# mLSTM scan: limits and arguments prepared two items ahead, three weight buffers, and the copy of the products behind the exponentials

### What is the reference?

```python
cum = jnp.cumsum(lf, axis=-1)
dmat = cum[..., :, None] - cum[..., None, :] + li[..., None, :]
dmat = jnp.where(causal, dmat, -jnp.inf)
...
m_t = jnp.maximum(m_inter, dmat.max(-1))
w = jnp.exp(dmat - m_t[..., None]) * jnp.einsum('bhtd,bhsd->bhts', qc, kc)
...
num = a_inter[..., None] * jnp.einsum('bhtd,bhde->bhte', qc, c_st) + jnp.einsum('bhts,bhse->bhte', w, vc)
den = a_inter * jnp.einsum('bhtd,bhd->bht', qc, n_st) + w.sum(-1)
h = num / jnp.maximum(jnp.abs(den), jnp.exp(-m_t))[..., None]
```

### What does the change do?

In PE's order the spreading of the limits is parted from the products and done two items ahead (`spread(n + 2)`), the products stay one ahead. ACT copies the limits of n+2 at the head of a step, then takes the exponentials of n+1, and copies the products of n+1 after them instead of before. DVE forms the arguments of n+2 at the end of step n. `w_all` and `w_lat` get a third buffer, and the waits on their last readers go back three items instead of two; `big` keeps two buffers. Outside the stage, the tile `cat`, which gathers the mixer's outputs, is no longer allocated and takes the place of the input tile `h` of the same size.

```diff
@@ -1515,7 +1515,7 @@
         out = st.ps("out", [P, 2, 2, 512])
 
         qk_sb = st.sb("qk_sb", [P, 3, 512])
-        w_all, w_lat = st.sb("w_all", [P, 2, 2, 2 * T]), st.sb("w_lat", [P, 2, 2, T])
+        w_all, w_lat = st.sb("w_all", [P, 3, 2, 2 * T]), st.sb("w_lat", [P, 3, 2, T])
         big = st.sb("big", [P, 2, 2 * T])
         share = st.sb("share", [P, 2, 2, 2])
         s_one, s_qk, s_qk_out, s_row, s_big, s_arg, s_exp, s_w, s_num, s_div, s_out = (
@@ -1523,16 +1523,19 @@
         items = [(h, d) for h in range(H) for d in range(2)]
         EXPS, TILES = 6, 2 * NT
         live = lambda n: 0 <= n < len(items)
-        steps = range(-1, len(items) + 1)
+        steps = range(-2, len(items) + 1)
         sums = lambda n: out[:, n % 2, :, 0:2 * (P + 1)].rearrange("p b (i e) -> p b i e", e=P + 1)
         with nc.Block() as block:
             @block.tensor
             def _(pe):
-                def prepare(n):
+                def spread(n):
                     h, d = items[n]
                     if n >= 1:
                         pe.wait_ge(s_big, n)
                     nc.tensor.matmul(row[:], select[:, h, :], rows[d][0][:], start=True, stop=True).then_inc(s_row, 1)
+
+                def queries(n):
+                    h, d = items[n]
                     if d == 0:
                         if h:
                             pe.wait_ge(s_qk_out, h)
@@ -1544,7 +1547,7 @@
                         ins.then_inc(s_qk, 1)
 
                 def weigh(n):
-                    h, b = items[n][0], n % 2
+                    h, b = items[n][0], n % 3
                     if n == 0:
                         pe.wait_ge(s_one, 1)
                     if n >= 2:
@@ -1561,7 +1564,7 @@
                     ins.then_inc(s_num, 1)
 
                 for n in steps:
-                    for work, item in ((prepare, n + 1), (weigh, n)):
+                    for work, item in ((spread, n + 2), (queries, n + 1), (weigh, n)):
                         if live(item):
                             work(item)
 
@@ -1571,15 +1574,15 @@
                 nc.vector.memset(ones, 1.0).then_inc(s_one, 1)
 
                 def arguments(n):
-                    d, b = items[n][1], n % 2
+                    d, b = items[n][1], n % 3
                     dve.wait_ge(s_big, n + 1)
-                    if n >= 2:
-                        dve.wait_ge(s_num, n - 1)
-                    nc.vector.tensor_tensor(w_all[:, b, :, 0:T], masks[:, d], over(big[:, b, 0:T], 2), ALU.subtract).then_inc(s_arg, 1)
-                    nc.vector.tensor_tensor(w_lat[:, b], masks[:, d], over(big[:, b, T:], 2), ALU.subtract).then_inc(s_arg, 1)
+                    if n >= 3:
+                        dve.wait_ge(s_num, n - 2)
+                    nc.vector.tensor_tensor(w_all[:, b, :, 0:T], masks[:, d], over(big[:, n % 2, 0:T], 2), ALU.subtract).then_inc(s_arg, 1)
+                    nc.vector.tensor_tensor(w_lat[:, b], masks[:, d], over(big[:, n % 2, T:], 2), ALU.subtract).then_inc(s_arg, 1)
 
                 def weights(n):
-                    h, b = items[n][0], n % 2
+                    h, b = items[n][0], n % 3
                     dve.wait_ge(s_exp, EXPS * (n + 1))
                     dve.wait_ge(s_qk_out, h + 1)
                     nc.vector.tensor_tensor(w_all[:, b], qk_sb[:, 0:2, :], w_all[:, b], ALU.mult).then_inc(s_w, 1)
@@ -1607,19 +1610,21 @@
                     ins.then_inc(s_out, 1)
 
                 for n in steps:
-                    for work, item in ((weights, n), (divide, n - 1), (arguments, n + 1)):
+                    for work, item in ((weights, n), (divide, n - 1), (arguments, n + 2)):
                         if live(item):
                             work(item)
 
             @block.scalar
             def _(act):
-                def copies(n):
-                    (h, d), b = items[n], n % 2
+                def limits(n):
                     act.wait_ge(s_row, n + 1)
                     if n >= 2:
                         act.wait_ge(s_arg, 2 * n - 2)
                         act.wait_ge(s_exp, EXPS * (n - 1))
-                    nc.scalar.activation(big[:, b], row[:], ACT.Copy).then_inc(s_big, 1)
+                    nc.scalar.activation(big[:, n % 2], row[:], ACT.Copy).then_inc(s_big, 1)
+
+                def products_out(n):
+                    h, d = items[n]
                     if d == 0:
                         act.wait_ge(s_qk, h + 1)
                         if h:
@@ -1628,20 +1633,20 @@
 
                 def exponentials(n):
                     h, d = items[n]
-                    b = n % 2
+                    b = n % 3
                     u = lambda s: u_cols[:, s, d, h:h + 1]
                     act.wait_ge(s_big, n + 1)
-                    if n >= 2:
-                        act.wait_ge(s_num, n - 1)
+                    if n >= 3:
+                        act.wait_ge(s_num, n - 2)
                     for s in range(2):
-                        nc.scalar.activation(w_all[:, b, s, T:], big[:, b, T:], ACT.Exp, bias=u(s), scale=-1.0).then_inc(s_exp, 1)
+                        nc.scalar.activation(w_all[:, b, s, T:], big[:, n % 2, T:], ACT.Exp, bias=u(s), scale=-1.0).then_inc(s_exp, 1)
                     act.wait_ge(s_arg, 2 * n + 2)
                     for s in range(2):
                         nc.scalar.activation(w_all[:, b, s, 0:T], w_all[:, b, s, 0:T], ACT.Exp, bias=u(s)).then_inc(s_exp, 1)
                         nc.scalar.activation(w_lat[:, b, s, :], w_lat[:, b, s, :], ACT.Exp, bias=u(s + 2)).then_inc(s_exp, 1)
 
                 for n in steps:
-                    for work, item in ((copies, n + 1), (exponentials, n + 1)):
+                    for work, item in ((limits, n + 2), (exponentials, n + 1), (products_out, n + 1)):
                         if live(item):
                             work(item)
 
@@ -2292,7 +2297,7 @@
 
     lat = slice(T, 2 * T)
     with Stage(nc, "mixab") as mix:
-        cat = mix.sb("cat", [P, KD, 2 * T])
+        cat = h
         qk = mix.sb("qk", [P, GQA + 1, 2 * T])
         v = mix.sb("v", [P, 2 * NT, H * (P + 1) + P])
         perm, tables, mask = mix.sb("perm", [P, P]), mix.sb("tables", [P, 2, T]), mix.sb("mask", [P, NT, 2 * T])
```

### What does the profiler show before the change?

The page is one execution under the profiler, slowest core; times in us unless marked ns, Lnnn a source line. Parts: engine busy times, 40 slices in busy tenths (PEclk is TensorE's granted clock), DMA queues, the critical chain, the costliest instruction groups (busy, mean ns, idle before and its releaser), DMA issues. The chain is left out here.

```text
span 3993.6 us, 35812 instructions
## 1 busy us (share of the span) xinstructions
PE 3000.2 (75%) x11908; PEld 1808.5 (45%) x11908; DVE 2292.4 (57%) x4958; ACT 1007.4 (25%) x2387; POOL 971.0 (24%) x874
## 2 busy tenths in 40 slices
PE   6768978988768787887777777777695655777776
PEld 1758967956556552332322322322373652223222
DVE  4567857863354586446655755555426578555554
ACT  1335415413243321111111111111233231111112
POOL 0000000000000214444544544444000034444441
PEclk9879979999888899999999999999897878999999
DMA  7515725652001229999999999999320128999995
GB/s 302 191 40 189 247 94 181 233 197 93 27 1 43 79 100 414 423 422 422 421 421 421 419 421 421 422 421 421 136 85 0 64 74 354 421 421 421 422 421 241
DMA packets 171076, 1053.02 MB, mean 264 GB/s; under 512 B 18845, under 2 KB 22685, under 8 KB 64049
## 3 DMA queue, kind: packets, MB, share of 16 engines
q0 software_dynamic: 119808, 838.91, 51.1%
q1 hardware_dynamic: 51120, 212.35, 14.8%
HBM read 1050.14 MB, written 1.05 MB: 263 GB/s over the span
## 5 line engine op out<-in xcount | busy, mean ns | idle before, releaser
L2084 PE MATMUL peer_fetch_summed<-peer_fetch_raw,peer_fetch_diag 128*128 128x512 f32 x3072 | 1438.6, 614 | 507.5 <-ACT peer_fetch_diag L2023 507.1
L1980 DVE CUSTOM_DVE_ANT_0 peer_fetch_raw<-peer_fetch_raw,peer_rows 128x1024 f32<-128x1024 f32 x768 | 939.7, 1225 | 853.1 <-DMA peer_fetch_raw<-in_peer_uv,peer_fetch_experts 852.5
L2084 PEld LDWEIGHTS peer_fetch_summed<-peer_fetch_raw,peer_fetch_diag 128*128 128x128 f32 x3072 | 564.9, 193 | 1371.8 <-ACT peer_fetch_diag L2023 782.3
L1902 POOL DMA_INDIRECT peer_fetch_raw<-in_peer_uv,peer_fetch_experts x768 | 859.5, 1119 | 1182.9 <-PE peer_fetch_summed L2084 1052.5
L2014 ACT ACTIVATE peer_fetch_gelu<-peer_fetch_score 128x2 f32<-128x2 f32 x384 | 78.1, 203 | 1629.5 <-DVE peer_fetch_score L1980 1629.5
L2023 ACT ACTIVATE peer_fetch_diag<-all_constants,peer_fetch_gelu 128x128 f32<-128x128 f32 x768 | 260.0, 386 | 0.6 <-issue 0.2
L1823 POOL TENSOR_TENSOR peer_keys_lo<-peer_pick_wq_raw,peer_keys_hi 128x256 fp32r<-128x256 f32 x8 | 5.6, 726 | 953.8 <-ACT peer_keys_hi L1797 953.8
L131 PE MATMUL ffn_up_acc<-first_h_hi,ffn_up_hi 128*128 128x256 f32 x704 | 198.9, 283 | 29.0 <-DVE ffn_up_lo L920 28.9
L131 PE MATMUL ffn_up_acc<-first_h_lo,ffn_up_hi 128*128 128x256 f32 x704 | 198.5, 282 | 0.0
L131 PE MATMUL ffn_up_acc<-first_h_hi,ffn_up_lo 128*128 128x256 f32 x704 | 198.3, 282 | 0.0
L131 PEld LDWEIGHTS ffn_up_acc<-first_h_hi,ffn_up_hi 128*128 128x128 f32 x704 | 134.0, 190 | 29.9 <-issue 29.7
(11 more groups left out here) (549 smaller groups left out, 4801.4 us busy)
## 6 DMA issues: line engine op xcount, KB each, us to landing
in_up_raw<-in_w_up SPq DMA_DIRECT2D x88, 512.0 KB, 4.3
mod_weights<-in_ada_w SPq DMA_DIRECT2D x24, 1024.0 KB, 7.4
first_h<-in_ada_w POOLq DMA_DIRECT2D x48, 512.0 KB, 5.3
peer_fetch_next_raw<-in_w_mod SPq DMA_DIRECT2D x24, 1024.0 KB, 9.0
ffn_down_raw<-in_w_down SPq DMA_DIRECT2D x32, 704.0 KB, 6.5
mod_weights<-in_w_mod SPq DMA_DIRECT2D x16, 1024.0 KB, 6.3
peer_pick_wq_raw<-in_peer_wq SPq DMA_DIRECT2D x32, 512.0 KB, 3.3
peer_fetch_raw<-in_peer_uv,peer_fetch_experts POOLq DMA_INDIRECT x768, 18.3
```

The costliest lines, as they stand in the source:

```text
L1902: nc.gpsimd.indirect_dma_start(raw[:, n % ring].rearrange("p c d -> p (c d)"), None, uv_rows, bass.IndirectOffsetOnAxis(index[:, i, e:e + ...
L1980: nc.vector.tensor_tensor_reduce(raw[:, n % ring, 0, :], raw[:, n % ring, 0, :], rows[:, i, :], 1.0, 0.0, ALU.mult, ALU.add, score[:, i, e ...
L2084: ins = nc.tensor.matmul(summed[:, i % 2, half, :], diag[:, n % dring, :], raw[:, n % ring, 1, half * 512:(half + 1) * 512], start=(e == 0 ...
```

### How fast was the old version?

| | |
|---|---|
| median of 3 runs | 4000.5 us (3992.57 to 4010.04) |
| the profiled execution | 3995.34 us |
| its span in the profile | 3993.6 us, 35812 instructions |
| PE / DVE / ACT / POOL busy over the span | 75% / 57% / 25% / 24% |
| largest group | 1438.6 us of PE in the PEER fetch (L2084) |

### What did the forecast say?

The prediction took a ring of waits between DVE, ACT and PE to bound the scan stage, 69.5 of 3993.6 us; 6 to 11 us saved over seven periods, first item 0.5 us later, some 9 us less: 3991 us, range 3980 to 4002.

### Faster or slower?

Run time stayed within half a per cent, down by 0.41%.

The median went from 4004.57 us (6 runs, 3992.57 to 4010.04) to 3987.24 us (6 runs, 3976.69 to 3989.74). The ratio is 0.9959 with a 95% interval of 0.9946 to 0.9973: 16 us less, between 11 and 22 us. That is under 0.5% of the run, but clear of the scatter.

What follows compares the result with a forecast made beforehand.

Steps and rivals of the forecast that it cites:

- waits set the pace: In the 69.5 us scan stage, no engine is full; a ring of waits between engines sets 7.1 us an item.
- the wait for the products: ACT waits 2.18 us for query-key products before a 1.45 us copy ahead of the exponentials; the change removes this wait.
- the ring: Scan stage: DVE idles 25.4 us for ACT's last exponential; ACT waits 3.31 us for DVE's arguments and 2.18 us for products.
- The term that was too small: Scan pace: going from 7.1 to between 5.5 and 6.2 us an item over seven periods saves 6 to 11 us.
- Its best case of 5.5 us: PE's own work an item in the scan, estimated with less waiting for weights and mostly full clock; at most 6.7 us.
- The later first item: The scan's first item starts about 0.5 us later, because the second spreading of limits comes before the first products.
- the full clock: PE in the scan: mostly full clock once its 13.2 us of waiting for weights shrinks, giving about 5.5 us an item.
- The strongest rival: PE at half clock through most of the denser scan stage: some 90 us there, 4021 us in all; chance 0.03.

### Why was the prediction right, and where it was too small?

**The main cause.** The changed order of the mLSTM scan lets PE work without a gap in the steady part, so that a pair of items (the two directions of one head) takes 10.43 us instead of 14.26, which is PE's own work at full clock. The stretch of the scan, from PE's first spreading of limits to ACT's first square of the norm behind it, went from 69.05 to 55.25 us, 13.80 us less, and the whole run from 4004.57 to 3987.24 us (ratio 0.9959, interval 0.9946 to 0.9973). With the scan's change alone and the shared output tile left out, the run took 3987.87 us against 4001.17 us (ratio 0.9964, interval 0.9946 to 0.9981), so no part of the gain that these runs can see comes from elsewhere.

**Right: the time and its direction.** The prediction gave 3991 us with a range of 3980 to 4002 and a 90% chance of staying within 0.5%. The time was 3987.24 us and the change 0.41%.

**Right: waits set the pace.** It said that the pace was set by waits, not by any engine: DVE idle 25.4 us for the last exponential, ACT waiting for late arguments and for the products that it copies. After the change DVE's wait is 8.9 us. 8.0 us of that end with the copy, which now stands behind the exponentials, but in the steady part PE doesn't wait for it. The arguments' part was shown by a run that kept the old order and only filled PE's idle wait with matmuls that nobody reads, which kept its clock up: every steady item then took 6.44 us, and ACT, once free, waited 3.31 us or 0.21 us more for the arguments before the exponentials that use them.

**Read too simply: the wait for the products.** The prediction counted ACT's 2.18 us wait for products and the 1.45 us copy as a second wait beside the one for the arguments. In the run just told the copy still stood first and ACT still waited 1.80 us for the products, and it cost nothing, because the arguments came later still. At full clock the two arms of the ring are nearly equal: the arguments hold a pair of items to 2 x 6.44 = 12.88 us (old order, PE's wait filled), products and copy to 12.56 us (limits and arguments two ahead, copy first, PE's wait filled). What made the second arm the longer one before was PE's half clock.

**Not said: that the parts only work together.** The copy moved alone saved 3.96 us of the stretch, of which 2.32 us was in the first item. Limits and arguments two ahead alone saved 0.44 us. Both with two weight buffers instead of three saved 1.93 us. Together with the third buffer they save 13.80 us. Each part opens one arm of a ring while another arm still closes it: with the copy moved, the exponentials still wait 3.32 us for the arguments; with the arguments early, products, copy and exponentials of a new head still stand in a row; with two buffers, DVE waits up to 4.66 us for PE to finish weighing. These are single traces with PE at half clock in parts of each, so the small sizes are rough; but each stretch is 9.8 us or more above that of the whole change.

**The term that was too small.** The prediction let the pace fall from 7.1 to between 5.5 and 6.2 us an item and so saved 6 to 11 us, 9 in the middle. The pace became 5.33 us (37.34 us over seven steps, from 50.27): 12.93 us saved in this term alone. Its best case of 5.5 us, an estimate, did count on PE mostly at full clock; measured, PE's work at full clock is 10.43 / 2 = 5.2 us an item, and the room up to 6.2 us was for gaps that the steady part doesn't have. Behind the last product the scan became 1.65 us shorter as well (6.95 us from 8.60), which the sum did not have: the last weighing, partly at half clock before, now ran at full clock. The later first item was priced at 0.5 us and cost 0.78 us (10.96 from 10.18). 12.93 + 1.65 - 0.78 = 13.80.

**Not seen: the clock was a link of the ring.** The prediction took the full clock for something that would come along when PE's waits shrank. But the half clock also held the old order back. Before the change PE idled 2.15 us or more ahead of each even item's weighing and then did all or part of it at half clock, up to 5.43 us (1112.45 - 1107.02, at a granted clock of 0.50) instead of 2.88, with the next head's spreading, products, copy and exponentials waiting behind it. From the trace of the kernel before, two even items, with the odd one between them at full clock:

```profile
1107.02 2.92 PE L1559 MATMUL mlstm_scan_out<-mixab_v,mlstm_scan_w_all 128*128 128x129 f32 x12 [2.15 <-DVE mlstm_scan_w_lat L1586]
1109.73 1.07 PE L1559 MATMUL mlstm_scan_out<-mixab_v,mlstm_scan_w_lat 128*128 128x129 f32 x4
...
1112.45 1.39 PE L1535 MATMUL mlstm_scan_row<-mlstm_row,mlstm_select 4*128 4x512 f32 x2
...
1116.46 1.50 PE L1559 MATMUL mlstm_scan_out<-mixab_v,mlstm_scan_w_all 128*128 128x129 f32 x12
1117.80 0.61 PE L1559 MATMUL mlstm_scan_out<-mixab_v,mlstm_scan_w_lat 128*128 128x129 f32 x4
...
1122.50 2.20 PE L1559 MATMUL mlstm_scan_out<-mixab_v,mlstm_scan_w_all 128*128 128x129 f32 x12 [2.15 <-DVE mlstm_scan_w_lat L1586]
1124.49 1.07 PE L1559 MATMUL mlstm_scan_out<-mixab_v,mlstm_scan_w_lat 128*128 128x129 f32 x4
```

Four useless matmuls in that wait, in the otherwise unchanged kernel, shortened the stretch by 4.07 us to 64.98 us. That is about 0.3 of the 13.80 us; the rest needs the new order. The same matmuls in the kernel with only limits and arguments two ahead were worth 5.66 us (68.61 to 62.95). The Trainium skill, "TensorE: Matmul & The Clock Gate", section "HAM oscillation — how this bites in real kernels", tells of a matmul kernel that waits for data at every K-tile and starts each of them cold. The traces here agree: the kernel before fell to half clock at every even item, behind a wait for weights instead of for a DMA. The waits in that account are about 3 to 5 us; here 2.15 us was enough.

**The strongest rival.** It had PE at half clock through most of the denser stage, 90 us for the stretch and 4021 us for the run. The opposite held: with fewer gaps PE was granted more full clock, 0.86 over the stretch instead of 0.79, and 0.88 in the two runs with its idle wait filled.

### What carries over to other kernels?

When engines hand items round in a ring, draw every arm that ends in the late instruction, and price a change by the longest arm that it leaves. Here two arms were within 0.3 us of each other for a pair of items (12.88 and 12.56 us at full clock), so that opening one gained little. The three small parts were worth 3.96 us (the copy alone), 0.44 us (two ahead alone) and 11.87 us (the third buffer, with the other two in place), so a part that shows nothing alone isn't thereby useless. Where PE idles 2 us ahead of each group of matmuls, compare the group's durations on both sides of the wait: if they double, the wait costs more than its own length. A few matmuls that nobody reads, put into that wait, show in one run how much of the time is the clock's.

### What did the runs show of the hardware?

PE's granted clock fell after quite short waits. In the kernel before, after the same 2.15 us of idling, twelve 128x129 matmul passes took 2.92, 2.20 and 2.77 us in three even items, instead of 1.50 to 1.61 at full clock, and groups of four behind them 1.07 us instead of 0.61. The shortest wait ahead of a weighing that ran in part at half clock was 1.55 us (in the kernel with the copy alone moved, 2.31 us for the twelve), the longest ahead of one at full clock 1.41 us (limits and arguments two ahead, with the filling; 1.61 us). With 1.97 us of the wait filled with matmuls that nobody reads, the three items that got them were weighed at full clock, and the stretch was shorter by 4.07 us in the kernel before and by 5.66 us in the one with limits and arguments two ahead and the copy first.
